# A gated recurrence on one core: decayed keys formed in the exponent, three weight remainders moved, bounds computed at the start

**Profile.** One profiled execution on the slowest core, in us unless ns is written; L12 is line 12 of the kernel. 1 busy time (PEld: TensorE's weight loads), 2 busy tenths in 40 slices (PEclk: granted clock), 3 DMA queues, 4 the chain that ended last, 5 costly groups with the idle time before them and its releaser, 6 DMA issues.

```text
span 1041.9 us, 23074 instructions
## 1 busy us (share of the span) xinstructions
PE 975.0 (94%) x9040; PEld 933.5 (90%) x9040; DVE 483.7 (46%) x824; ACT 534.2 (51%) x785; POOL 658.8 (63%) x271
## 2 busy tenths in 40 slices
PE   5998999998989868999999999999999999999997
PEld 5987787897989867999999998999998989999996
DVE  4346333767459865433332113375464663333112
ACT  6576554575743536544444346676521565444441
POOL 2785234375799932787877875554323279888782
PEclk9998899999999988999999999999999999999998
DMA  8643122243533220565555454333002046555551
GB/s 332 201 162 121 62 82 81 82 142 121 163 121 102 82 101 21 165 206 174 178 166 180 163 182 133 111 122 112 32 4 84 25 163 217 182 187 188 182 177 56
DMA packets 39041, 139.79 MB, mean 134 GB/s; under 512 B 4272, under 2 KB 5552, under 8 KB 38832
## 3 DMA queue, kind: packets, MB, share of 16 engines
q1 hardware_dynamic: 38960, 138.62, 40.0%
HBM read 137.55 MB, written 1.05 MB: 133 GB/s over the span
## 4 chain that ended last, share of the span: by engine, by line
PE 50%; issue 25%; POOL 16%; DVE 6%; ACT 2%; DMA 0%; POOLq 0%; SPq 0%; ACTq 0%; DVEq 0%
PE ps L693 49%; POOL wlo L628 15%; DVE qkl L1884 4%; DVE hT L1920 1%; ACT whi L1505 1%; DVE hA L2228 1%; POOL rN L673 0%; ACT dif L1433 0%; DMA xT<-in_x 0%; POOL dif L652 0%; DVE hA L1884 0%; ACT rstd L1433 0%; DVE aL L1928 0%; PE ps L1240 0%; POOL dif L655 0%
## 5 line engine op out<-in xcount | busy, mean ns | idle before, releaser
L628 POOL TENSOR_TENSOR wlo<-ring,whi 128x1024 fp32r<-128x1024 f32 x251 | 616.0, 2473 | 337.2 <-ACT whi L1505 319.0
L1505 ACT ACTIVATE whi<-ring 128x1024 fp32r<-128x1024 f32 x253 | 266.8, 1060 | 200.0 <-PE ps L693 169.1
L693 PE MATMUL ps<-aH,whi 128*128 128x256 f32 (+1 forms) x760 | 226.1, 298 | 18.2 <-DVE aL L1928 5.6
L693 PE MATMUL ps<-fxH,whi 128*128 128x256 f32 (+1 forms) x768 | 219.3, 286 | 2.8 <-POOL wlo L628 2.7
L693 PE MATMUL ps<-aH,wlo 128*128 128x256 f32 (+1 forms) x760 | 220.6, 290 | 0.0
L693 PE MATMUL ps<-aL,whi 128*128 128x256 f32 (+1 forms) x760 | 220.4, 290 | 0.0
L693 PE MATMUL ps<-fxH,wlo 128*128 128x256 f32 (+1 forms) x768 | 218.8, 285 | 0.0
L693 PE MATMUL ps<-fxL,whi 128*128 128x256 f32 (+1 forms) x768 | 218.4, 284 | 0.0
L693 PEld LDWEIGHTS ps<-aH,whi 128*128 128x128 f32 x760 | 149.6, 197 | 24.5 <-issue 13.8
L693 PEld LDWEIGHTS ps<-aL,whi 128*128 128x128 f32 x760 | 149.2, 196 | 0.3 <-issue 0.2
L693 PEld LDWEIGHTS ps<-aH,wlo 128*128 128x128 f32 x760 | 149.2, 196 | 0.0
(11 more groups left out here) (353 smaller groups left out, 1449.9 us busy)
## 6 DMA issues: line engine op xcount, KB each, us to landing
ring<-in_stream SPq DMA_DIRECT2D x253, 512.0 KB, 3.8
cst<-in_cst SPq DMA_DIRECT2D x1, 1325.0 KB, 12.6
xT<-in_x SPq DMA_DIRECT2D x4, 272.0 KB, 3.6
out<-hT SPq DMA_DIRECT2D x4, 256.0 KB, 2.5
row<-in_row SPq DMA_DIRECT2D x1, 898.0 KB, 9.0
cst<-in_cst SPq DMA_DIRECT2D x1, 640.0 KB, 10.0
mat<-in_mat SPq DMA_DIRECT2D x1, 576.0 KB, 13.5
vec<-in_vec SPq DMA_DIRECT2D x1, 135.0 KB, 3.7
```

The lines of the kernel that those rows point to most:

```text
L628: nc.gpsimd.tensor_tensor(wlo[:, s, :], ring[:, s, :], whi[:, s, :].bitcast(F32), ALU.subtract).then_inc(S("w_split"), 1)
L693: return nc.tensor.matmul(out, lhsT, rhs, start=start, stop=stop, skip_group_check=True)
L1505: nc.scalar.activation(whi[:, v % SLOTS, :], ring[:, v % SLOTS, :], ACT.Copy).then_inc(S("w_high"), 1)
```

**Timings so far.**

| | before |
|---|---|
| median of 3 runs (range) | 1045.11 us (1043.86 to 1045.83) |
| the profiled execution's own time | 1043.71 us |
| its span in the trace | 1041.9 us |
| mean granted TensorE clock | 0.979 |
| busy: TensorE / VectorE / ScalarE / GpSimd | 975.0 / 483.7 / 534.2 / 658.8 us |
| chain that ended last, by engine | PE 50%, issue 25%, POOL 16%, DVE 6%, ACT 2% |

**Computes.**

```python
def hgrn2_layer(h, w_in, b_in, lb, head_norm, w_out):
    proj = h @ w_in + b_in
    fp, iv, qp, z = jnp.split(proj, 4, axis=-1)
    logf = jnp.log(lb + (1.0 - lb) * jax.nn.sigmoid(fp))
    k = (1.0 - lb) * jax.nn.sigmoid(-fp)
    q = jax.nn.silu(qp)
    o = hgrn2_chunkwise(heads(q), heads(k), heads(iv), heads(logf))
    o = rms_norm(o, head_norm)
    return (o * jax.nn.silu(z)) @ w_out

# S_t = diag(f_t) S_{t-1} + k_t v_t^T ;  o_t = S_t^T q_t
# so the score of query j and key s <= j is  sum_c q[j,c] k[s,c] exp(cum[j,c] - cum[s,c]),
# with cum the running sum of logf
```

**Modification.** The logarithm of the keys is taken once, with a floor of 2e-38 (`k_log`), and the running sum is subtracted from it (`key_log`). GpSimd then adds the middle's running sum to that logarithm for the left half, in one of two half-size operations, and ScalarE's exponential writes the decayed keys straight into `qkl`; VectorE's key products are gone. At the last level ScalarE takes the running sum as it is, with the middle's value as a bias per head, and GpSimd does nothing. The remainders of units 23, 27 and 31 are formed by VectorE. The bias of the query units moves from ScalarE to VectorE. The forget gate's tanh is clamped to -1 and 1 by one more operation for each unit. The bounds are computed inside the first norm, by an exponential and a reciprocal, and the two memsets for the scan move behind the forget units.

```diff
-DECAYS_AT = {20: 1, 21: 2, 23: 3, 25: 4, 27: 5, 28: 6, 30: 7, 31: 8}
+DECAYS_AT = {20: 1, 21: 2, 23: 3, 25: 4, 27: 5, 28: 6, 30: 7}
+V_LOW_AT = {20: 23, 24: 27, 27: 31}
+V_LOWS = tuple(V_LOW_AT.values())
+TINY = 2e-38
...
+        fLK = hT[:, :, TM:TT]
...  (GpSimd, decays)
                 if lev >= 3:
-                    pool.wait_ge(S("lev_qk"), 2 * lev - 2)
-                if lev < 8:
-                    nc.gpsimd.tensor_tensor(d, cv, cv[:, :, b - 1:b].broadcast_to([P, n, 2 * b]), ALU.subtract).then_inc(S("lev_d"), 1)
-                else:
-                    nc.gpsimd.tensor_tensor(d[:, :, 0:b], cv[:, :, 0:b], cv[:, :, b - 1:b].broadcast_to([P, n, b]),
-                                            ALU.subtract).then_inc(S("lev_d"), 1)
-                    nc.gpsimd.tensor_copy(d[:, :, b:], cv[:, :, b:]).then_inc(S("lev_d"), 1)
+                    pool.wait_ge(S("lev_qk"), lev - 1)
+                nc.gpsimd.tensor_tensor(d[:, :, :, 0:b], kv[:, :, :, 0:b], ends, ALU.add).then_inc(S("lev_d"), 1)
+                nc.gpsimd.tensor_tensor(d[:, :, :, b:], cv[:, :, :, b:], ends, ALU.subtract).then_inc(S("lev_d"), 1)
...
-            pool.wait_ge(*once("f_scan"))
+            pool.wait_ge(*once("key_log"))
             for j in range(20, H_UNITS):
                 if j in DECAYS_AT:
                     decays(DECAYS_AT[j])
-                low((U_H + j) % SLOTS, U_H + j)
+                if j in V_LOWS:
+                    pool.wait_ge(S("w_split"), U_H + j)
+                    pool.wait_ge(S("w_split_v"), V_LOWS.index(j) + 1)
+                    pool.sem_inc(S("w_split"), 1)
+                else:
+                    low((U_H + j) % SLOTS, U_H + j)
...  (ScalarE, norm0)
                 norm("norm0", T)
+                act.wait_ge(*once("lb_arg"))
+                func(lbs[:, 0, :], lbs[:, 0, :], ACT.Exp, "lb_e")
...  (ScalarE, hgrn_in)
-                act.wait_ge(*once("lb_arg"))
-                func(lbs[:, 0, :], lbs[:, 0, :], ACT.Tanh, "lb_th", scale=0.5)
...
-                        func(now, now, ACT.Identity, bias=V("qp_b", j - H_Q))
+                        act.wait_ge(S("q_biased"), j - H_Q + 1)
                         func(fQ[:, j - H_Q, :], now, ACT.Tanh, "q_th", scale=0.5)
...
-                        act.wait_ge(S("f_ready"), 8)
+                        act.wait_ge(S("drained_v"), drained("v", G_H + 7))
                         func(fF[:], fF[:], ACT.Ln, "f_log")
+                        func(fLK, fK[:], ACT.Ln, "k_log", bias=eps[:, 5:6])
...  (ScalarE, powers)
-                    act.wait_ge(S("lev_d"), lev + (1 if lev < 7 else 2))
-                    func(d[:, :, 0:b], d[:, :, 0:b], ACT.Exp, "lev_e", scale=-1.0)
-                    func(d[:, :, b:], d[:, :, b:], ACT.Exp, "lev_e")
+                    if lev >= 2:
+                        act.wait_ge(S("lev_s"), 4 * (lev - 1))
+                    if lev < 8:
+                        act.wait_ge(S("lev_d"), 2 * lev)
+                        func(o[:, :, 0:b], d[:, :, 0:b], ACT.Exp, "lev_e")
+                        func(d[:, :, b:], d[:, :, b:], ACT.Exp, "lev_e")
+                    else:
+                        cv = fC.rearrange("p (n w) -> p n w", w=2 * b)
+                        act.wait_ge(S("lev_qk"), lev - 1)
+                        for n in range(8):
+                            func(o[:, n, 0:b], fLK[:, n, 0:b], ACT.Exp, "lev_e" if n == 7 else "act_step", bias=cv[:, n, b - 1:b])
+                        func(d[:, :, b:], cv[:, :, b:], ACT.Exp, "lev_e")
...  (VectorE, first norm)
+                    if first and j == KT + lag - 1:
+                        forget_bounds()
...
+            def forget_bounds():
+                dve.wait_ge(*once("lb_e"))
+                ts(lbs[:, 0, :], lbs[:, 0, :], 2.0, 2.0, ALU.mult, ALU.add)
+                step(nc.vector.reciprocal(lbs[:, 1, :], lbs[:, 0, :]))
+                ts(lbs[:, 2, :], lbs[:, 1, :], -1.0, 1.0, ALU.mult, ALU.add)
+                ts(lbs[:, 3, :], lbs[:, 1, :], -0.5, None, ALU.mult)
...  (VectorE, hgrn_in)
-                tt(lb(0), l0, l1, ALU.subtract, "lb_arg")
-                dve.wait_ge(*once("lb_th"))
-                ts(lb(1), lb(0), -0.25, 0.25, ALU.mult, ALU.add)
-                ts(lb(2), lb(1), -1.0, 1.0, ALU.mult, ALU.add)
-                ts(lb(3), lb(1), 0.5, None, ALU.mult)
-                ts(lb(4), lb(1), -0.5, None, ALU.mult)
-                step(nc.vector.memset(dif[:, 0, :], 1.0))
-                step(nc.vector.memset(dif[:, 0, :].rearrange("p (n w) -> p n w", w=P)[:, :, 0:1], 0.0))
                 for j in range(8):
                     dve.wait_ge(S("f_th"), j + 1)
-                    ts(fF[:, j, :], now, lbs[:, 1, j:j + 1], lbs[:, 2, j:j + 1], ALU.mult, ALU.add, "f_ready")
-                    ts(fK[:, j, :], now, lbs[:, 4, j:j + 1], lbs[:, 3, j:j + 1], ALU.mult, ALU.add, "drained_v")
-                for m in range(8):
-                    twice_gated(G_H + H_Q + m, fQ[:, m, :], "q_th", m)
-                    if m == 3:
+                    ts(now, now, 1.0, -1.0, ALU.min, ALU.max)
+                    ts(fK[:, j, :], now, 1.0, lbs[:, 3, j:j + 1], ALU.subtract, ALU.mult, "f_ready")
+                    ts(fF[:, j, :], now, lbs[:, 1, j:j + 1], lbs[:, 2, j:j + 1], ALU.mult, ALU.add, "drained_v")
+                for m in range(9):
+                    if m < 8:
+                        now = ps[:, (G_H + H_Q + m) % MM_BANKS, 0:T]
+                        dve.wait_ge(S("w_used"), used_by(G_H + H_Q + m))
+                        ts(now, now, V("qp_b", m), None, ALU.add, sem="q_biased")
+                    if m == 0:
+                        step(nc.vector.memset(dif[:, 0, :], 1.0))
+                        step(nc.vector.memset(dif[:, 0, :].rearrange("p (n w) -> p n w", w=P)[:, :, 0:1], 0.0))
+                    else:
+                        twice_gated(G_H + H_Q + m - 1, fQ[:, m - 1, :], "q_th", m - 1)
+                    if m == 4:
                         dve.wait_ge(*once("f_log"))
-                        step(... tensor_tensor_scan(fC, ...), "f_scan")
+                        step(... tensor_tensor_scan(fC, ...))
+                    if m == 5:
+                        dve.wait_ge(*once("k_log"))
+                        tt(fLK, fLK, fC.rearrange("p (a b) -> p a b", a=8), ALU.subtract, "key_log")
...
+                    if j in V_LOW_AT:
+                        low_of_unit(V_LOW_AT[j])
...  (VectorE, products)
                 dve.wait_ge(S("lev_e"), 2 * lev)
-                if lev >= 3:
-                    dve.wait_ge(S("lev_s"), 4 * (lev - 1))
-                tt(o[:, :, 0:b], d[:, :, 0:b], flat(fK)[:, :, 0:b], ALU.mult, "lev_qk")
                 tt(o[:, :, b:], d[:, :, b:], flat(fQ)[:, :, b:], ALU.mult, "lev_qk")
```

More of the change, by code:

```diff
@@ L337 @@
     "ScalarE": (
-        "log1p", "nqk_sq", "hx_sq", "hx_th", "hx_f", "kc_sq", "kc_rs", "gates_th", "nz_th", "cmp_e", "qk_th",
-        "mh_sq", "mh_rs", "lb_th", "f_log", "hg_sq", "hg_sq2", "hg_rs", "hg_rs2",
+        "lb_e", "log1p", "nqk_sq", "hx_sq", "hx_th", "hx_f", "kc_sq", "kc_rs", "gates_th", "nz_th", "cmp_e", "qk_th",
+        "mh_sq", "mh_rs", "f_log", "k_log", "hg_sq", "hg_sq2", "hg_rs", "hg_rs2",
         "lora_th", "g_th", "decay_th", "a_th", "kk_sq", "kk_rs", "e_c", "e_cx", "e_nc", ),
     "VectorE": (
-        "logf", "hx_arg", "gelu_ready", "kc_n", "kc_ready", "cmp_sub", "cmp_p", "lb_arg", "f_scan",
+        "lb_arg", "logf", "hx_arg", "gelu_ready", "kc_n", "kc_ready", "cmp_sub", "cmp_p", "key_log",
         "kk_raw", "kk_n2", "cum", "cum_x", "bonus_in", "g_in", "bonus_out"),
@@ L417, in program @@
         xT = sb("xT", [P, KT, TT])
+        lbs = sb("lbs", [P, 4, 8])
         own = ExitStack()
@@ L427, in program @@
         cst = sb("cst", [P, CST1])
-        eps = sb("eps", [P, 5])
+        eps = sb("eps", [P, 6])
         ident_bf = sb("ident_bf", [P, P], BF16)
@@ L497, in program @@
         qkl = sb("qkl", [P, 2, 8 * T], at=hg)
-        lbs = sb("lbs", [P, 6, 8], at=hg)
         hX = sb("hX", [P, 8, P], at=hg)
@@ L645, in decays @@
                 b = (LEVELS + (P,))[lev - 1]
-                n = 8 * T // (2 * b)
-                cv = fC.rearrange("p (n w) -> p n w", w=2 * b)
-                d = dif[:, (lev - 1) % 2, :].rearrange("p (n w) -> p n w", w=2 * b)
+                per_head = lambda t: t.rearrange("p (h n w) -> p h n w", h=8, w=2 * b)
+                cv, d = per_head(fC), per_head(dif[:, (lev - 1) % 2, :])
+                kv = fLK.rearrange("p h (n w) -> p h n w", w=2 * b)
+                ends = cv[:, :, :, b - 1:b].broadcast_to([P, 8, T // (2 * b), b])
                 if lev >= 3:
-                    pool.wait_ge(S("lev_qk"), 2 * lev - 2)
-                if lev < 8:
-                    nc.gpsimd.tensor_tensor(d, cv, cv[:, :, b - 1:b].broadcast_to([P, n, 2 * b]), ALU.subtract).then_inc(S("lev_d"), 1)
-                else:
-                    nc.gpsimd.tensor_tensor(d[:, :, 0:b], cv[:, :, 0:b], cv[:, :, b - 1:b].broadcast_to([P, n, b]),
```

(59 more changed lines are left out.)

**After the run.** The kernel needs nearly the same time, 0.31% less.

The median is 1042.26 us (1039.74 to 1043.01, 12 runs) against 1045.17 us for the kernel before on the same chip. The ratio is 0.9969, with a 95% interval of 0.9959 to 0.9979: faster by 0.3%, 2.9 us between the medians, where 11 were forecast. The span in the trace is 1037.9 us, the mean granted clock 0.978.

What follows compares the result with a forecast made beforehand. TensorE was taken as the bound over most of the kernel, but idle around the change while VectorE or GpSimd was full or nearly so. The terms 5 - 1 - 2 + 9 = 11 us gave 1034 us, range 1025 to 1042.

Steps and rivals of the forecast that it cites:

- The entry: Start of the recurrence layer: with bounds ready and memsets later, most of TensorE's idle time returns, about 5 us gained.
- The first norm: First norm, where the bounds now sit before the last split: about 1 us lost.
- The scan: Around the scan: a second logarithm on ScalarE and a subtraction over all keys on VectorE, about 2 us lost.
- The levels: Recurrence levels: VectorE and GpSimd get below TensorE's pace, so its idle time there is regained, 9 us taken.
- three stretches: 340 to 350, 360 to 370 and 370 to 380 us: TensorE idle 2.2, 3.5 and 4.2 us, about 10 us gainable.
- the serial tail: End of the levels: ScalarE's last keys, gate unit, products and level 7 wait in turn, so 9 us is taken.
- The strongest way to be slower: Six levels: new ScalarE and GpSimd waits hold up weights about 2 us each, about 1048 us; chance of slower 0.08.

**Why the prediction was too high.**

The forecast was 11 us, from 1045 to 1034; 2.9 us came (1045.17 to 1042.26). In what follows the stage is the stretch of the trace from the recurrence layer's norm to its output projection, 166.5 us before and 163.5 after, and the lead is the time at which a step begins before minus the time at which it begins after. Units are the weight tiles that stream through, and levels the steps that build the scores between them. The forecast's four terms, one by one:

**The entry, 5 us gained: held.** Two tiny operations on the bounds (4.74 us) and a memset (1.76 us) stood ahead of the first forget unit's drain, with 4.3 us of idle TensorE and a slower clock behind (0.83 over 250 to 260 us). After, TensorE has no gap there, and by the tenth unit the lead is 6.5 us, 0.5 of it from before the stage. With the entry alone put into the kernel before, the time fell from 1043.81 to 1038.66 us, and its lead of 6.0 us over the stage was whole up to level 7.

**The first norm, 1 us lost: not seen.** VectorE's last split there begins at 19.6 us instead of 18.5, but TensorE is busy for 28.0 us of the first 40 in both traces, and the stage accounts for the 2.9 us between the medians.

**The scan, 2 us lost: too small.** ScalarE's stretch of logarithms and table loads grew from 4.5 to 6.6 us, and GpSimd, idle for 5.5 us behind it, then formed six remainders at 3.4 us each on average (3.0 before) while the scan and the new 3.27 us subtraction ran on VectorE. TensorE waited for weights for 5.2 us where it had waited 1.8. The lead fell from 6.5 to 2.9 us: 3.6 lost. With the entry alone nothing was lost here, so the loss belongs to the rest of the change; its parts were not separated.

**The levels, 9 us gained: the step that failed.** By the traces this term came to 0.5 us: 5.2 lost at level 1 and 5.7 gained behind it. The prediction took TensorE's idle time in three stretches, about 10 us, as the price of a full VectorE and a full GpSimd, to be had back once they carried less. Most of it had another cause, and this is the main cause of the small result. A single hole of 7.68 us ahead of level 7 came from the order of ScalarE's work: it came to the last level's exponentials behind unit 28, waited there, and drained unit 29 only afterwards, while VectorE stood waiting for unit 29 ahead of level 7's product. The change replaced what ScalarE waits for (GpSimd's differences before, level 6's scores after) and kept the place of the wait, so the hole is 7.03 us after. With those exponentials one unit later, and nothing else, the changed kernel took 1032.53 us against 1043.81 for the kernel before, and the hole was 0.20 us. The same one-line move in the kernel before, with every key product still in place, took it from 1044.57 to 1037.30 us, and the hole fell to 0.81 us. So the hole was not the price of a full VectorE and a full GpSimd; with their load kept and only the order changed, TensorE waited these 0.81 us, and 2.33 us ahead of level 8.

Work that was taken away did shorten the path to level 7, but not the hole by much. VectorE's products on that path went from 6.7 to 2.2 us; ScalarE's last exponentials, nine operations instead of two, went from 2.2 to 4.5 us; and TensorE came to the hole 2.8 us earlier. A sign was in the trace before: in 360 to 370 us VectorE is busy for 5.09 us of 10, which is no full engine, and GpSimd, which is full there, was forming remainders that TensorE's wait did not end on. The prediction did name the serial tail, and took only a fraction off for it.

The other part of this miss is a new loss at level 1. The prediction had only the remaining query product getting cheaper. There it took 10.29 us instead of 3.32 (7.8 for both products before), since GpSimd ran four operations back to back and VectorE got no turn between them. TensorE stood idle for 5.4 us, then ran the level at a mean clock of 0.68 over 310 to 320 us, in 6.25 us instead of 3.81. The lead went from 2.9 to -2.2 us by level 2, and a good part of the entry's gain was gone. When GpSimd was made to wait once, the product ended 1.1 us after GpSimd stopped and level 1 followed it without the clock falling; the time was 1039.05 us against 1043.81, 1.9 us better than the change alone by the medians and 1.4 by the stage, which is not clear of the change's own interval. Of 6.6 us won by level 4, 4.1 went in a wait and a slower clock at level 5 and 1.1 in a slower clock at level 7. With the exponentials moved as well, the time was 1028.09 us.

What was right in this term is levels 2 to 6. TensorE's waits for VectorE there, 0.6 to 1.6 us each, are gone, TensorE is full from 320 to 360 us, and the lead rises from -2.2 to 2.7 us up to level 6; the slightly shorter hole brings it to 3.4 at level 7.

The sum by the traces is 6.5 - 3.6 - 5.2 + 5.7 = 3.4 us, of which 0.5 us was there before the stage began. The recurrence's new arithmetic was worth about as much as it lost at level 1; the entry paid for the whole result. The strongest way to be slower, new waits at each level that hold up the weights, did not come about: GpSimd stood for 5.6 us up to 320.8 us, where the program has it wait for VectorE's first remainder, but TensorE was full from 320 to 360 us.

Open: why VectorE's product gets its turn between two GpSimd operations at most levels and not at level 1, and how much of level 1's loss is to be had by itself.

**What to carry to other kernels.**

Idle time of the bounding engine is not one sum: for each hole, follow the chain to the operation that ended it, and take the hole as a gain only if the change makes that operation end sooner against the engine that waits for it. Where an in-order engine meets a wait ahead of work that others need, moving the wait behind that work by one step can be worth more than taking work away: 7.3 and 8.4 us by the medians here for one line, against 2.9 for a rewrite of the stage. An operation that is made faster, or split in two, on one of two engines that hinder each other is to be checked for the turn that the other one gets.

**What was not expected of the hardware.**

The Trainium skill, in "SBUF — State Buffer", section "SBUF: two separate sides", says that the two engines' shared port pair is an exclusive lock held for the whole instruction, and that the other engine blocks. The trace agrees, in that at later levels the product ended 1.1 us after one GpSimd operation; but at level 1 it was passed over at three boundaries between GpSimd operations in succession, so that one instruction's length was no bound on its wait.

The clock did not follow the length of a hole alone. With GpSimd's one wait added, TensorE waited 2.42 us ahead of level 5 and the level took 5.26 us, at a mean granted clock of 0.83 over 340 to 350 us; with the last exponentials moved as well it waited 2.41 us at the same level and took 3.81 us, at 1.00.
